# Cross-attention's output projection: the sums of activations move to its step six, and residual additions move ahead of weight splits

**Trace summary.** How to read it: one execution, slowest core, us unless ns; L and a number is a source line. 1 busy time by engine, 2 the same in 40 slices (tenths; PEclk the granted TensorE clock), 3 DMA queues, 4 the chain that set the end, 5 groups by cost and what they waited for, 6 DMA issues and landing times.

```text
span 1198.0 us, 16405 instructions
## 1 busy us (share of the span) xinstructions
PE 1186.2 (99%) x5421; PEld 983.2 (82%) x5421; DVE 930.4 (78%) x1171; ACT 673.6 (56%) x881; POOL 83.5 (7%) x89
## 2 busy tenths in 40 slices
PE   9999999999999999999999999999999999999997
PEld 8888888888888888788888888888888888888885
DVE  5755555557855666999899899989989989978886
ACT  5665555446644575666556555655555555545553
POOL 0042332200210000000000000000000000000000
PEclk9999999999999999999999999999999999999999
DMA  9865455556555544465666567556656666665663
GB/s 339 295 211 173 162 175 177 173 175 225 163 191 182 189 158 141 148 222 176 203 201 199 186 199 229 169 196 205 210 181 204 209 212 199 214 218 173 202 206 141
DMA packets 65851, 234.52 MB, mean 196 GB/s; under 512 B 7696, under 2 KB 8464, under 8 KB 65424
## 3 DMA queue, kind: packets, MB, share of 16 engines
q1 hardware_dynamic: 63072, 225.60, 57.4%
q10 hardware_dynamic: 2736, 8.35, 1.9%
HBM read 231.83 MB, written 2.10 MB: 195 GB/s over the span
## 4 chain that ended last, share of the span: by engine, by line
PE 92%; DVE 4%; DMA 1%; ACT 1%; issue 1%; SPq 0%; POOLq 0%; POOL 0%; ACTq 0%; DVEq 0%
PE ps L489 24%; PE ps L491 24%; PE ps L490 23%; PE ps L732 6%; PE ps L734 6%; PE ps L733 6%; DVE wlo L1602 2%; DMA raw<-w_stream 1%; PE ps L521 1%; DVE wsum L1609 0%; ACT whi L1141 0%; PE ps L604 0%; PE ps L559 0%; PE ps L564 0%; PE ps L688 0%
## 5 line engine op out<-in xcount | busy, mean ns | idle before, releaser
L1141 ACT ACTIVATE whi<-raw 128x1024 fp32r<-128x1024 f32 (+1 forms) x309 | 303.7, 992 | 214.6 <-PE ps L491 94.2
L1602 DVE TENSOR_TENSOR wlo<-raw,whi 128x1024 fp32r<-128x1024 f32 (+1 forms) x309 | 345.3, 1137 | 25.2 <-ACT whi L1141 24.4
L1271 DVE TENSOR_TENSOR wlo<-raw,whi 128x1024 fp32r<-128x1024 f32 x160 | 198.7, 1245 | 112.7 <-ACT whi L893 112.5
L489 PE MATMUL ps<-whi,ahi 128*128 128x512 f32 x600 | 235.6, 393 | 0.0
L491 PE MATMUL ps<-whi,alo 128*128 128x512 f32 x600 | 233.7, 390 | 0.0
L490 PE MATMUL ps<-wlo,ahi 128*128 128x512 f32 x600 | 233.5, 389 | 0.0
L893 ACT ACTIVATE whi<-raw 128x1024 fp32r<-128x1024 f32 x160 | 168.4, 1058 | 107.1 <-PE ps L491 94.7
L489 PE MATMUL ps<-whi,bhi 128*128 128x512 f32 x448 | 180.1, 402 | 0.8 <-DVE wlo L1271 0.7
L491 PE MATMUL ps<-whi,blo 128*128 128x512 f32 x448 | 175.1, 391 | 0.0
L490 PE MATMUL ps<-wlo,bhi 128*128 128x512 f32 x448 | 174.5, 389 | 0.0
L491 PEld LDWEIGHTS ps<-whi,alo 128*128 128x128 f32 x600 | 112.6, 188 | 23.7
(11 more groups left out here) (244 smaller groups left out, 1489.9 us busy)
## 6 DMA issues: line engine op xcount, KB each, us to landing
raw<-w_stream SPq DMA_DIRECT2D x422, 512.0 KB, 4.1
res<-x_in ACTq DMA_DIRECT2D x4, 512.0 KB, 8.0
stage<-mem_in ACTq DMA_DIRECT2D x4, 512.0 KB, 6.4
proj<-mem_T ACTq DMA_DIRECT2D x2, 1024.0 KB, 9.4
stage<-x_T SPq DMA_DIRECT2D x7, 256.0 KB, 6.9
y_out<-res SPq DMA_DIRECT2D x4, 320.0 KB, 3.0
raw<-w_stream SPq DMA_DIRECT2D x4, 256.0 KB, 4.7
gfin<-g_final ACTq DMA_DIRECT2D x1, 1024.0 KB, 4.8
```

The source lines that it names most:

```text
L489: nc.tensor.matmul(bank, lhsT=a_h, rhs=w_h, start=start, stop=False)
L1141: nc.scalar.activation(whi_here, src, ACT.Copy).then_inc(hi_ready, 1)
L1271: vec.tensor_tensor(tile_pair(wlo, j), tile_pair(raw, j), tile_pair(whi, j).bitcast(f32), ALU.subtract).then_inc(lo_ready, 1)
L1602: vec.tensor_tensor(lo_here, src, hi_here.bitcast(f32), ALU.subtract).then_inc(lo_ready, 1)
```

**Starting point.**

| what | value |
|---|---|
| median of the timed runs | 1200.52 us |
| the profiled execution's own time | 1199.66 us |
| span of its trace | 1198.0 us |
| TensorE matmul busy | 1186.2 us (99%) |
| VectorE busy | 930.4 us (78%) |
| ScalarE busy | 673.6 us (56%) |
| chain that ended last, by engine | PE 92%, DVE 4%, DMA 1%, ACT 1%, issue 1% |

**Task.**

```python
def memory_cross_attention(h, m, w_xq, w_xkv, w_xo):
    ...
    o = jnp.einsum('bhqm,bmhd->bqhd', p, v).reshape(bsz, s_len, XATTN_WIDTH)
    return o @ w_xo

def swiglu(h, w_gate, w_up, w_down):
    return (jax.nn.silu(h @ w_gate) * (h @ w_up)) @ w_down

    ...
    x = x + memory_cross_attention(h, m, w_xq[l], w_xkv[l], w_xo[l])
    h = rms_norm(x, g_ffn[l])
    x = x + swiglu(h, w_gate[l], w_up[l], w_down[l])
```

**Patch.** On VectorE the four instructions of `s_forms` run at step six of the output projection, behind that step's weight split, and no longer in step 0 of the first chunk. The low parts of the sums (`s_lows`, the same two instructions, now a function) run in step 0 of the chunk and no longer in step 1. The residual addition of a group stands ahead of the weight split of its step, in steps two, four and six of the projection and in step 0 of the chunk. On ScalarE the two casts of the sums stand ahead of the chunk's loop and no longer in its step 1, behind two weight casts. No instruction is added or dropped besides one wait for the units' high parts in `s_forms`.

```diff
--- before.py
+++ after.py
@@ -1121,6 +1121,10 @@
                     for n in range(2):
                         u = 2 * ((j - J_XO) // SXO - 1) + n
                         unit(U_H3 + u, KS * u, C_FFN, ahi)
+            act.wait_ge(s_made, 1)
+            nc.scalar.activation(ahi[:, 0:KS * QUADS:KS, P:2 * P], asum[:, 0], ACT.Copy)
+            nc.scalar.activation(sfh[:].rearrange("p f n m -> p (f n m)"),
+                                 asum[:, 1:QUAD_PARTS].rearrange("p f n m -> p (f n m)"), ACT.Copy).then_inc(s_hi, 1)
 
             def part_cast(v, j, part, sums, vt=0, jt=0):
 
@@ -1181,11 +1185,6 @@
 
             for p in range(CHUNK):
                 chunk_cast(0, p + LEAD)
-                if p == 1:
-                    act.wait_ge(s_made, 1)
-                    nc.scalar.activation(ahi[:, 0:KS * QUADS:KS, P:2 * P], asum[:, 0], ACT.Copy)
-                    nc.scalar.activation(sfh[:].rearrange("p f n m -> p (f n m)"),
-                                         asum[:, 1:QUAD_PARTS].rearrange("p f n m -> p (f n m)"), ACT.Copy).then_inc(s_hi, 1)
                 if p == 2:
                     for u in (SPG - 2, SPG - 1):
                         unit(U_H3 + u, KS * u, C_FFN, ahi)
@@ -1542,11 +1541,34 @@
                 vec.tensor_tensor(oxlo[:, h, :], ps[:, 4 + h, 0:SEQ], oxhi[:, h, :].bitcast(f32),
                                   ALU.subtract).then_inc(xo_lo, 1)
             dve.wait_ge(squares, 3 * TT)
+            def s_forms():
+
+                dve.wait_ge(unit_hi, U_H3 + QUADS)
+                a11, a21, a12, a22 = (araw[:, :, k, t, :] for k in range(KS) for t in range(TT))
+                forms = asum
+                vec.tensor_tensor(forms[:, 0], a21, a22, ALU.add).then_inc(s_sums, 1)
+                vec.tensor_tensor(forms[:, 2], a21, a11, ALU.subtract)
+                dve.wait_ge(s_sums, 1)
+                vec.tensor_tensor(forms[:, 1], forms[:, 0], a11, ALU.subtract).then_inc(s_sums, 1)
+                dve.wait_ge(s_sums, 2)
+                vec.tensor_tensor(forms[:, 3], a12, forms[:, 1], ALU.subtract).then_inc(s_made, 1)
+
+            def s_lows():
+
+                dve.wait_ge(s_hi, 1)
+                vec.tensor_tensor(alo[:, 0:KS * QUADS:KS, P:2 * P], asum[:, 0],
+                                  ahi[:, 0:KS * QUADS:KS, P:2 * P].bitcast(f32), ALU.subtract)
+                vec.tensor_tensor(sfl[:].rearrange("p f n m -> p (f n m)"),
+                                  asum[:, 1:QUAD_PARTS].rearrange("p f n m -> p (f n m)"),
+                                  sfh[:].rearrange("p f n m -> p (f n m)").bitcast(f32), ALU.subtract).then_inc(s_lo, 1)
+
             for j in range(J_XO + 1, J_FF):
-                split(j + LEAD)
                 n = j - J_XO
                 if n % SXO == 0:
                     add_group(G_XO + n // SXO - 1, j)
+                split(j + LEAD)
+                if n == 3 * SXO:
+                    s_forms()
                 if n % SXO == 1 and n > SXO:
                     for m in range(2):
                         u = 2 * (n // SXO - 1) + m
@@ -1670,29 +1692,12 @@
                 vec.tensor_tensor(c12, fact[:, 0, :], c12, ALU.add)
                 vec.tensor_tensor(c22, fact[:, 1, :], c22, ALU.add).then_inc(combined, 1)
 
-            def s_forms():
-
-                a11, a21, a12, a22 = (araw[:, :, k, t, :] for k in range(KS) for t in range(TT))
-                forms = asum
-                vec.tensor_tensor(forms[:, 0], a21, a22, ALU.add).then_inc(s_sums, 1)
-                vec.tensor_tensor(forms[:, 2], a21, a11, ALU.subtract)
-                dve.wait_ge(s_sums, 1)
-                vec.tensor_tensor(forms[:, 1], forms[:, 0], a11, ALU.subtract).then_inc(s_sums, 1)
-                dve.wait_ge(s_sums, 2)
-                vec.tensor_tensor(forms[:, 3], a12, forms[:, 1], ALU.subtract).then_inc(s_made, 1)
-
             for p in range(CHUNK):
+                if p == 0:
+                    add_group(G_FF - 1, J_FF)
                 chunk_split(0, p + LEAD)
                 if p == 0:
-                    add_group(G_FF - 1, J_FF)
-                    s_forms()
-                if p == 1:
-                    dve.wait_ge(s_hi, 1)
-                    vec.tensor_tensor(alo[:, 0:KS * QUADS:KS, P:2 * P], asum[:, 0],
-                                      ahi[:, 0:KS * QUADS:KS, P:2 * P].bitcast(f32), ALU.subtract)
-                    vec.tensor_tensor(sfl[:].rearrange("p f n m -> p (f n m)"),
-                                      asum[:, 1:QUAD_PARTS].rearrange("p f n m -> p (f n m)"),
-                                      sfh[:].rearrange("p f n m -> p (f n m)").bitcast(f32), ALU.subtract).then_inc(s_lo, 1)
+                    s_lows()
                 if p == 3:
                     for u in (SPG - 2, SPG - 1):
                         unit(U_H3 + u, KS * u, C_FFN, ahi, alo)
```

**Predicted.** Nearly the whole kernel was taken as bound by TensorE, with VectorE's list the limit in the first quad. Terms 0.61 + 0.49 = 1.10 us gave 1200.52 - 1.10 = 1199.4 us, range 1198.5 to 1200.6 us.

**After the run.** The edit hardly moved the run time (-0.17%).

The kernel became faster by 0.17%: 1197.7 us median of 20 runs against 1199.91 us of 20 runs of the kernel before, ratio 0.9983 with a 95% interval from 0.9977 to 0.9990. The forecast was a gain of 1.10 us down to 1199.4 us, from 1198.5 to 1200.6 us.

A forecast was written before the change was run, and what follows sets the result against it.

The forecast's parts named there:

- VectorE's list decides: In the chunk's first quad TensorE waits 1.03 us for summed weights' low part; VectorE, busy all 6.00 us, is the limit.
- The earlier start: In the projection, additions ahead of splits let transposes start 0.61 us sooner; following units and VectorE's list move as much.
- The waits on VectorE's way: Sums at step six fill the 0.49 us in which VectorE waits for the next unit's high parts.
- The wait of the quad's last part: In the first quad, TensorE's wait for the fourth part, 1.03 us, hardly shrinks but ends 1.10 us sooner.
- The ceiling of 1.85 us: All TensorE idle time from 464 to 522 us, 0.15% of the kernel; a gain over 0.2% is hardly open.
- The forecast's way to a slower kernel: 2.08 us of sums delay the last group's addition; transposes and quad come about 1 us later: 1201.5 us.
- The base: Time of the kernel before, from which the forecast subtracts its gain: 1200.52 us.

**Why the prediction had the right mechanism and too small a gain.**

Below, a split is VectorE's subtraction that makes the low part of a weight tile, a unit is 256 columns of the projection's result that TensorE transposes, a quad is one of the first chunk's three groups of tiles, and an engine's list is its instructions in program order. Times in the form "at 37.67 us" count from the projection's first matmul.

**The main cause.** The change is faster because VectorE's list, which sets when the first chunk's quads get their weights, runs 1.74 us earlier: after the change it begins the low part of the first quad's summed weights at 36.40 us, in the kernel before at 38.14 us. 0.81 us of it is an earlier start, 0.93 us are waits on the way that have gone. TensorE's first matmul of the quad's last part, which uses these weights, follows it: at 37.67 us against 39.40 us. With one more VectorE instruction of 1.13 us in the changed kernel that matmul came 1.11 us later, which shows that VectorE's list is the limit there. With the additions alone the matmul came 0.89 us sooner than in the kernel before, with the sums alone 0.52 us; the rest of the 1.73 us needs both, as with the sums alone TensorE comes last there, by 0.15 us, and the smaller waits behind the units stay. A matmul of the third quad came 0.77 us sooner with the additions alone, 0.80 us with the sums alone and 1.85 us with both, so neither part is the minor one.

**Which engine sets the end of the change's stretch.** The forecast said that TensorE waits for VectorE at the transposes and in the first quad, and that VectorE's list decides. That held. ScalarE had waited 3.10 us for the sums, but nothing on VectorE hung on that wait: with ScalarE's casts of the sums put back to their old place the matmul came at 37.66 us, as with the whole change, and in the kernel before no cast that followed the wait held up VectorE ahead of the first quad's last part.

**The earlier start was mis-sized: forecast 0.61 us, measured 0.81 us.** With the residual addition ahead of the split TensorE no longer waits for it at the transposes, and the forecast took for this the idle time that the trace names there. But that idle time is counted from the modelled end of the matmul before. Matmuls last 0.39 us in the records and begin 0.23 us apart, so the matmul that began at 478.99 us could have been followed at 479.22 us, and the transposes began at 479.99 us: a real wait of 0.77 us. The Trainium skill, on the page Perfetto Trace Analysis, section Tensor Engine Instruction (MATMUL, LD_WEIGHTS), says that the profiler estimates the end of TensorE's instructions; the trace fits that, with records of 0.39 us at starts 0.23 us apart. By their starts the transposes came 0.75 us sooner (15.46 and 14.71 us), and the other 0.06 us is in their recorded length, 1.09 us behind the wait and 1.03 us without one. With only the addition of the projection's step four moved, the low parts of the units began at 16.91 us in place of 17.75 us, so this one addition is the whole of the term.

**The waits on VectorE's way were mis-sized: forecast 0.49 us, measured 0.93 us.** The forecast counted only the wait that the sums fill. The wait of VectorE for the high parts of units 4 and 5, named as 0.49 us, was worth 0.57 us by the starts. Three more waits, none of which the trace named, were not counted: two splits that came up just as ScalarE's cast ended (one cast lasts from 488.58 to 489.65 us and its split begins at 489.69 us), and one that waited for the low parts of the sums. Each cost 0.10 to 0.11 us. Overlap that is lost would make 0.08 us of that: splits last 1.22 us and begin 1.14 us apart when nothing holds them, so VectorE's instructions begin before the record of the one ahead has ended. On the same page the Trainium skill says in the section Optimizing Scalar/DVE Operations that of the profiled latency of a VectorE instruction's data access the half in which its writes are acknowledged overlaps with the next instruction; the 0.08 us between 1.22 and 1.14 us may be of that kind, but no run here separates its parts.

**The wait of the quad's last part was forecast to hardly shrink, and shrank from 1.03 to 0.38 us.** This step failed with the two terms: TensorE reaches the quad 0.92 us sooner (33.73 us against 34.65 us), VectorE 1.74 us sooner, and the forecast had VectorE at only 1.10 us.

**The ceiling of 1.85 us was none.** It was the length of the stretch from 464 to 522 us, 58.00 us, less TensorE's busy time. After the change that sum still shows 58.00 - 57.53 = 0.47 us of idle time, so only 1.38 us of it went, while the third quad came 1.85 us sooner. Idle time behind modelled ends leaves out a part of each wait, as at the transposes (0.61 us named, 0.77 us by the starts). That the third quad's gain equals the ceiling is chance.

**The forecast's way to a slower kernel** was that the sums push the last group's addition past the point where TensorE wants its transposes. In the changed kernel the addition begins at 489.88 us and the transposes at 491.73 us do not wait. With the sums alone they waited 0.63 us, and even then the first quad took up most of it: its last part began 1.42 us after VectorE began the low part of the summed weights, 0.15 us more than the 1.27 us by which it follows where VectorE is last, and the kernel was not slower (1199.31 us against 1199.91 us). With the whole change and only the chunk's addition put back they waited 0.62 us, and that part came at 37.97 us in place of 37.67 us.

**The base.** The forecast started from 1200.52 us, the median of three runs; over 20 runs the kernel before has 1199.91 us. The same kernel had 1200.54 us over 21 runs of a later set, so this is a difference between sets of runs and no step of the forecast. Of the 1.7 us between forecast and result 0.6 us is this, and 1.1 us is the gain, 2.2 us in the runs against a forecast of 1.10 us. The trace accounts for 1.85 us of the 2.2 us; the rest is within the interval of the ratio.

**What to carry to other kernels.**

When an in-order engine feeds a saturated one, follow its list by the start times of its instructions and not by the idle times that the trace names: here the gain of the new order came out as the list's earlier start plus every place where the step from one start to the next was longer than elsewhere. On TensorE, measure a wait from the start of the instruction before plus the usual step. Put an instruction that needs nothing fresh, such as an addition to the residual, where the next one in line would only just get its input.

**What the runs showed of the hardware that I had not expected.**

A wait that ends just as the engine comes up to it still costs VectorE 0.10 to 0.11 us, and no idle time is named for it: the split behind the units began 1.68 us after them, against 1.58 us for an addition or a split that had its input long before.

A matmul of the chunk's third quad begins 5.35 to 5.36 us after VectorE's first instruction of that quad in all eight profiles. That instruction follows a cast of ScalarE for which a wait for a transfer of weights is named each time (1.38 to 1.64 us). So a part of the time hangs on landings of weights: the step from VectorE's first instruction of the second quad to that of the third varied from 8.29 to 8.52 us, with transfers of the same size.
